# Changing the order in which expert weights are asked for, from the third round of a grouped MoE on

**Profile.** One profiled execution on the slowest core, in us unless ns is written; L12 is line 12 of the kernel. 1 busy time (PEld: TensorE's weight loads), 2 busy tenths in 40 slices (PEclk: granted clock), 3 DMA queues, 4 the chain that ended last, 5 costly groups with the idle time before them and its releaser, 6 DMA issues.

```text
span 489.5 us, 7880 instructions
## 1 busy us (share of the span) xinstructions
PE 470.9 (96%) x3253; PEld 302.8 (62%) x3253; DVE 239.4 (49%) x395; ACT 176.2 (36%) x263; POOL 6.3 (1%) x19
## 2 busy tenths in 40 slices
PE   7999999999999999999998999999999999997992
PEld 6997998878788888888885434434343343422331
DVE  5857766676658275576458631331315030503034
ACT  5645554785694073336182200201012011200104
POOL 4000000000000000000000000000000000000000
PEclk9999999999999999999998999999999999999997
DMA  8987485431443980947579499999999999999932
GB/s 279 387 238 295 173 313 202 173 120 52 173 171 112 407 341 0 341 175 279 237 304 383 173 422 421 420 380 424 395 426 420 423 420 422 424 417 424 418 143 86
DMA packets 37615, 144.58 MB, mean 295 GB/s; under 512 B 4552, under 2 KB 7248, under 8 KB 25296
## 3 DMA queue, kind: packets, MB, share of 16 engines
q1 hardware_dynamic: 37584, 144.14, 75.0%
HBM read 143.09 MB, written 1.05 MB: 294 GB/s over the span
## 4 chain that ended last, share of the span: by engine, by line
PE 86%; DMA 6%; DVE 4%; ACT 2%; issue 1%; SPq 0%; DVEq 0%; ACTq 0%
PE bank L1478 31%; PE bank L1722 31%; PE bank L1465 11%; DMA ring<-in_moe_w 5%; PE bank L1713 3%; PE bank L1733 3%; DMA ring<-in_w_in 2%; PE bank L1576 1%; PE bank L1797 1%; DVE x_lo L902 1%; ACT gate L853 1%; PE bank L1563 1%; PE bank L1590 0%; DVE ring_lo L877 0%; DVE xn L1425 0%
## 5 line engine op out<-in xcount | busy, mean ns | idle before, releaser
L1722 PE MATMUL bank<-ring,work 128*32 128x512 f32 x1280 | 141.1, 593 | 4.3 <-DMA ring<-in_moe_w 2.9
L1722 PEld LDWEIGHTS bank<-ring,work 128*32 128x32 f32 x1280 | 39.8, 110 | 94.3 <-issue 88.2
L877 DVE TENSOR_TENSOR ring_lo<-ring,w_hi 128x2048 fp32r<-128x2048 f32 x38 | 86.3, 2286 | 19.9 <-ACT w_hi L631 19.9
L631 ACT ACTIVATE w_hi<-ring 128x2048 fp32r<-128x2048 f32 x37 | 70.3, 1911 | 54.0 <-DMA ring<-in_w_in 27.6
L1381 DVE SCALAR_TENSOR_TENSOR work<-bank,st,work 128x512 f32<-128x512 f32 x8 | 9.1, 1137 | 69.2 <-PE bank L1722 69.2
L1478 PE MATMUL bank<-w_hi,x_hi 128*128 128x512 f32 x144 | 39.5, 396 | 0.0
L1478 PE MATMUL bank<-w_hi,x_lo 128*128 128x512 f32 x144 | 38.6, 390 | 0.0
L1478 PE MATMUL bank<-ring_lo,x_hi 128*128 128x512 f32 x144 | 38.5, 389 | 0.0
L1478 PEld LDWEIGHTS bank<-w_hi,x_lo 128*128 128x128 f32 x144 | 27.0, 188 | 5.7
L1478 PEld LDWEIGHTS bank<-ring_lo,x_hi 128*128 128x128 f32 x144 | 27.0, 188 | 5.7
L1478 PEld LDWEIGHTS bank<-w_hi,x_hi 128*128 128x128 f32 x144 | 26.4, 188 | 6.2 <-issue 0.8
(11 more groups left out here) (284 smaller groups left out, 583.4 us busy)
## 6 DMA issues: line engine op xcount, KB each, us to landing
ring<-in_moe_w SPq DMA_DIRECT2D x80, 1024.0 KB, 12.2
ring<-in_w_in SPq DMA_DIRECT2D x13, 2048.0 KB, 9.6
late_slot<-in_moe_w SPq DMA_DIRECT2D x16, 1024.0 KB, 14.6
ring<-in_w_out SPq DMA_DIRECT2D x2, 2048.0 KB, 11.0
ring<-in_w_in SPq DMA_DIRECT2D x2, 1024.0 KB, 8.8
ring<-in_w_up_b SPq DMA_DIRECT2D x1, 2048.0 KB, 8.6
ring<-in_w_up_c SPq DMA_DIRECT2D x1, 2048.0 KB, 7.3
ring<-in_w_up_a SPq DMA_DIRECT2D x1, 2048.0 KB, 9.2
```

Of the source, the lines that this page charges most:

```text
L631: act.activation(hi(q), raw(q), ACT.Copy).then_inc(w_hi_ready, 1)
L877: dve.tensor_tensor(lo(q), raw(q), hi(q).bitcast(F32), ALU.subtract).then_inc(w_lo_ready, 1)
L1722: ins = pe.matmul(bank[cols, dst, :], lhsT[:, k, first + j * STRIP:first + (j + 1) * STRIP], rhs[e][:, k, :], start=(k == 0), stop=(k == n ...
```

**Old kernel.**

| | before |
|---|---|
| median of 3 runs | 490.95 us |
| the profiled execution's own time | 491.23 us |
| its span | 489.5 us |
| PE busy | 470.9 us (96%) |
| DMA, mean over the span | 295 GB/s, 144.58 MB |
| chain that ended last | PE 86%, DMA 6% |
| PE L1722 (expert products, 1536 records in all) | 141.1 + 28.2 us busy |

**Task.**

```python
def grouped_moe(xn, router_w, router_bias, w1, w3, w2):
    ...
    h = jax.nn.silu(jnp.einsum('td,edf->tef', xt, w1)) * jnp.einsum('td,edf->tef', xt, w3)
    h = h * gate[:, :, None].astype(h.dtype)
    y = jnp.einsum('tef,efd->td', h, w2)
    return y.reshape(bsz, seq, d)
```

**Patch.** The iteration m = 1 is written out with its old order. The loop now starts at m = 2, so here it runs once, for passes 5 and 6. In it the waits on the gate product are gone: behind the down product SyncE issues the next pass's w2, then the w1 of the pass two on, then its w3.

```diff
+            next_x = experts((XA, XB), 2)
+            pass_w1(3, 0, next_x)
+            this_y, next_y = experts((YA, YB), 1), experts((YA, YB), 2)
+            pass_w2(3, this_y)
+            for b in range(2):
+                load_pair(b, W3_SLOTS[0], moe_w3, next_x, w3_in[0])
+            pass_w1(4, 1, next_y)
+            pass_w2(4, next_x)
+            for b in range(2):
+                load_pair(b, W3_SLOTS[1], moe_w3, next_y, w3_in[1])
+
             last = sp.value_load(plan[0:1, ROUNDS_ROW, 1:2], min_val=MAIN - 1, max_val=ROUNDS - 2)
-            with sp.Fori(1, last) as m:
-
-                next_x = experts((XA, XB), m + 1)
-                pass_w1(2 * m + 1, 0, next_x)
-                this_y, next_y = experts((YA, YB), m), experts((YA, YB), m + 1)
+            with sp.Fori(2, last) as m:
+
+                this_y, next_x, next_y = experts((YA, YB), m), experts((XA, XB), m + 1), experts((YA, YB), m + 1)
                 pass_w2(2 * m + 1, this_y)
                 for b in range(2):
+                    load_pair(b, W1_SLOTS[0], moe_w1, next_x, w1_in[0])
+                for b in range(2):
                     load_pair(b, W3_SLOTS[0], moe_w3, next_x, w3_in[0])
-                pass_w1(2 * m + 2, 1, next_y)
                 pass_w2(2 * m + 2, next_x)
+                for b in range(2):
+                    load_pair(b, W1_SLOTS[1], moe_w1, next_y, w1_in[1])
                 for b in range(2):
                     load_pair(b, W3_SLOTS[1], moe_w3, next_y, w3_in[1])
```

**Predicted.** TensorE (25.5 us a pass) and the load queue (29.8 us a pass) were taken to run almost level; 490.95 us less 1.58 - 0.76 + 1.32 = 2.1 us gave 488.8 us, range 487.2 to 490.6.

**Effect.** Run time stayed within half a per cent, down by 0.49%.

| | before | after |
|---|---|---|
| median | 490.63 us (489.99 to 492.49) | 488.17 us (487.62 to 490.73) |
| ratio, 95% interval | 1 | 0.9951 [0.9933, 0.9969] |
| the profiled execution's own time, its span | 491.23, 489.5 us | 487.81, 486.1 us |
| first expert product to the end of the span | 218.7 us | 216.4 us |

The kernel became 2.46 us faster, 0.49%. Both kernels were timed on the same chip. The last row of the table is the span less the start of the first expert product (270.80 us before). Everything up to that product is the same code in both kernels; where it starts differs between executions by about a microsecond, so traces are compared from there.

What follows compares the result with a forecast made beforehand.

Steps and rivals of the forecast that it cites:

- The main cause: Down product of pass 7: w2 moved ahead of 4.2 MB of w1, about 10 us, so its load wait goes.
- forecast: near 440: The w2 awaited by the down product of pass 7 should land near 440 us.
- The gain's size: Ahead of and within pass 7's down product: 1.58 - 0.76 + 1.32 = 2.1 us come back, 0.76 being ScalarE's.
- The empty queue in pass 5: Load queue in pass 5: runs dry near 397 us, for 1 to 2 us, before the next request at 397.2.
- The slack behind it: Last down product: loads end near 469 us, weights needed at 472.7, so some 3.6 us of gap cost nothing.
- The stated way to a slower kernel: Queue empty 8 us in pass 5, last w2 4.4 us late, 493.2 us; slower by over 0.5% had chance 0.07.
- the other loads of passes 7 and 8: w1 and w3 of passes 7 and 8 were to land some microseconds before use.

**Why the prediction was right, and where a step of it missed.**

**The main cause.** The down weights of pass 7 (the first pass of the last round) no longer stand in SyncE's queue behind 4.2 MB of gate weights that pass 8 needs later. Before, TensorE stood idle for 1.58 and 1.32 us ahead of the two halves of that down product, both times until a load landed; after, one wait of 0.77 us is left, ended by ScalarE. Pass 7 shrinks from 27.18 us (427.30 to 454.48) to 24.85 (426.20 to 451.05), 2.33 us; the medians differ by 2.46 us. With the new order in pass 6 alone the same wait vanishes and the stage from the first expert product to the end takes 216.35 us, as with the whole change (216.41) and against 218.70 before. With it in pass 5 alone there was no gain (ratio 1.0008), and with only the loop's iteration written out none either (1.0007).

The Trainium skill, in "DMA: Bandwidth & Descriptors", section "Queues, rings and completion order", says that on each DMA engine the descriptors of one issuing engine are consumed in ring order. The trace agrees: before, the awaited load landed 23.00 us after it was issued; after, issued behind the same product but with no gate weights of pass 8 in front of it, it landed in 14.5 us, at 440.1 us (forecast: near 440), and no product waited for it.

**The gain's size: right, 0.2 us short.** The sum was 1.58 - 0.76 + 1.32 = 2.1 us, because the wait for ScalarE (0.76 us in pass 8) would show once the load no longer hid it; it did, with 0.77 us. The rest is that a product cut in two by a wait takes 3.64 + 3.64 us and an uncut one 7.07.

**The empty queue in pass 5: right.** From the rate and the number of loads the queue was to run dry near 397 us for 1 to 2 us. It did between 395 and 400 us, with 308 GB/s instead of 423, a loss of 1.35 us. Counted from the first expert product, the last load of the kernel landed 1.0 us later than before (471.2 - 269.69 = 201.5 us against 471.2 - 270.80 = 200.4).

**The slack behind it: mis-sized.** The prediction put the last load "near 469 us" before, and so some 3.6 us of slack once TensorE is 2.1 us earlier. That 469 came from spreading the bytes of one 5.5 us slice (86 GB/s) at the full rate. The rate falls off before the end: here is the DMA rate of the kernel before from 460 to 480 us, in 40 slices of 0.5 us:

```profile
GB/s 451 385 459 377 442 459 377 459 377 426 475 377 442 410 410 459 377 262 115 115 66 16 0 0 0 0 0 0 0 0 0 0 0 0 0 0 0 0 0 0
```

Between 469 and 471 us it moves 115, 115, 66 and 16 GB/s, and the load itself tells its landing: issued at 454.1 us, it took 17.1 us, so it landed at 471.2. The use, too, comes a little earlier than the 472.7 us of the forecast. After the change the weights of the second half of the last down product were loaded into the array 471.20 - 467.76 = 3.44 us behind the product's start, held up by the load, and TensorE lost only 0.02 us; so 3.44 us is about the latest they may come. In the times of the trace before, with pass 7 shorter by 2.33 us, that is 471.18 + 3.44 - 2.33 = 472.3 us. So the slack was 472.3 - 471.2 = 1.1 us, not 3.6, and the last load's delay of 1.0 us used up nearly all of it.

Three other runs bear this out. With pass 6 alone reordered, the last load lands at 452.2 + 19.5 = 471.7 us in one trace and its use begins at 469.23 + 3.44 = 472.7, and at 470.0 against 467.54 + 3.44 = 471.0 in the other: there 1.0 us of slack is still in place. The same error hid in the estimate for deferring the gate weights from the second round on: 10 us more of empty queue cost 8.8 us over the change, so some 1.2 us of them were free, not 3.6. The stated way to a slower kernel was thus real, and closer than the prediction had it: no slack was left, where the prediction counted on about 2 us. The forecast that the other loads of passes 7 and 8 land some microseconds before their use also held only narrowly at its tightest place: after the change the last up weights of pass 8 land at 433.1 + 26.9 = 460.0 us, 1.4 us ahead of their use at 457.94 + 3.44 = 461.4.

So the time was forecast rightly, and by the mechanism named, but that the empty queue of pass 5 cost nothing was luck. With the new order in pass 5 alone, the same empty queue brought the load that pass 7 awaited 2.1 us later, as against 1.0 us for the last load of the whole change; against this slack a delay of 2.1 us would have cost some 1.0 us of the gain, by estimate. That half of the change gives nothing and spends the reserve.

**What to carry to other kernels.**

Where one queue carries loads of several depths of prefetch, ask for the load with the nearest use first: here 4.2 MB asked for early, but needed a pass later, cost 2.3 us. Deferring requests is free only while the queue still has work; count the bytes ahead against the time to the next request, and take the end of the last load from its own issue and time to landing: a coarse mean of the rate put it 2 us too early here. When a change has two symmetrical halves, try each alone: here one carried all of the gain and the other only used up slack.

**What the runs showed of the hardware that was not expected.**

The start of the first expert product, behind the same TensorE code in every kernel, differs by over half of what the change is worth. Busy time by engine in two of the slices of 3 us before it (the third figure from the end is the granted clock of TensorE), before:

```profile
259.00:262.00 3.00, 3.00 (x8) 1.01 (x6) 2.59 (x15) 0.68 (x1) 0.00 (x0) 1.00 1.03 431
...
265.00:268.00 3.00, 2.87 (x13) 2.65 (x13) 2.72 (x9) 0.48 (x2) 0.00 (x0) 0.54 0.97 396
```

and after:

```profile
259.00:262.00 3.00, 3.00 (x6) 1.21 (x5) 2.59 (x16) 0.74 (x1) 0.00 (x0) 0.59 1.00 421
...
265.00:268.00 3.00, 2.87 (x21) 2.32 (x20) 2.72 (x9) 0.95 (x3) 0.00 (x0) 1.00 0.99 407
```

The clock falls to its lower level of 1.2 GHz for a part of a slice (0.54 and 0.59 are means over both levels), at one of two places. After the change it does so in the routing stretch, from 258 us on, and TensorE has only 6 products in the slice from 259 us. Before, it keeps its upper level there, with 8 products in that slice and 1.16 us of idleness in the next, and falls behind it, in the gathers, from 265 us on: 13 products in that slice, where the other trace has 21. With the early fall the first expert product started at 269.35 to 269.76 us, in four traces; with the late one at 270.80, 271.15 and 272.45, in three. The trace with only the iteration written out has no fall in either place and 269.40 us, so the early fall costs that product nothing that can be seen, and the late one over a microsecond. In that trace, and in the one with the new order in pass 5 alone, the clock falls in the wait ahead of the down product of pass 7 (a mean of 0.58 between 446 and 450 us in the latter). Why the fall comes at one time or the other was not tried; nor was how much of the spread of one kernel's times (2 to 4 us) it makes. It is why the traces are compared from that product on.
